# An encoder layer with dilated attention and a Fourier branch: the first head pair loaded into tiles that the last projection tile frees early, and three score steps between the last channel mixes

## The chip, the cores and the metric

The kernel runs as one program on the eight cores of one Trainium2 chip. Each core has its own five engines and its own part of the rows; no core reads what another writes. The time is that of the device for one execution, and the slowest core sets it. All times are in microseconds (us) unless marked otherwise. PE is the matrix engine (its loads of the stationary operand are listed as PEld), DVE the vector engine, ACT the scalar engine, POOL the general engine, and SP the engine that here only issues DMAs; POOL issues a few as well.

## The reference

Two sequences of 4096 and 2048 rows go through the same layer. Cut to what matters:

```python
def encoder_layer(x, norm_g, w_in, q_g, k_g, rel_bias, w_four, w_out):
    h = rmsnorm(x, norm_g)
    proj = h @ w_in
    q, k, v, g_attn, u, g_four = jnp.split(
        proj, [D_ATTN, 2 * D_ATTN, 3 * D_ATTN, 4 * D_ATTN, 4 * D_ATTN + D_FOURIER], axis=-1)
    q = rmsnorm(q.reshape(B, S, N_ATTN_HEADS, HEAD_DIM), q_g)
    k = rmsnorm(k.reshape(B, S, N_ATTN_HEADS, HEAD_DIM), k_g)
    ...
    for window, dil in PATTERNS:          # ((128, 1), (512, 4), (2048, 16))
        o, l = dilated_window_attention(q, k, v, rel_bias, window, dil)
    ...
    attn = (outs merged by softmax of their denominators) * jax.nn.silu(g_attn)
    mixed = jnp.fft.fftn(u by groups, axes=(1, 3), norm="ortho").real
    four = jnp.einsum('bsgc,gce->bsge', mixed, w_four).reshape(B, S, D_FOURIER)
    four = four * jax.nn.silu(g_four)
    return x + jnp.concatenate([attn, four], axis=-1) @ w_out
```

The width is 1024; there are 12 attention heads of 64 and 4 Fourier groups of 64. Every query of a pattern sees up to 64 keys on each side, at distances that are multiples of the dilation, with a bias by distance.

## The kernel before

A core owns 832 rows of one sequence and runs three blocks one after the other: the projection (`project`), the attention (`attention`) and the combination with the output product (`combine`). What one block hands to the next goes through scratch tensors in device memory: `k`, `q`, `v`, the gate rows (`gate`), the Fourier rows (`four`), and the lines of bias (`line`).

**Projection.** The rows come in tiles of 128, one tile to a job. The last seven jobs are the core's own rows; they make queries, gates and the end of the Fourier branch. A job multiplies its rows by up to four chunks of weight columns, `product(j, c)`: chunk 0 (512 columns of queries), chunk 1 (256 of queries, 256 of gates), chunk 2 (512 of gates) and chunk 3 (256 of Fourier gates). The last job takes them in the order 0, 1, 2, 3. Operands are split in a high and a low part, so each product is three matrix products. All weights lie in one pair of tiles, `w_hi` and `w_lo`, and the rows in two pairs, `x_hi` and `x_lo`, by the parity of the job. In the own jobs PE also does pieces of the Fourier branch after each chunk: "first", "second" (with the tables `second`) and last the seven channel mixes ("mix"), one for each tile of own rows. Mixes 0 and 1 stand after chunk 2 of the last job, mixes 2 to 6 after chunk 3. ACT copies the even mixes out of their bank and DVE the odd ones; SP stores each (`keep_four`). The heads of a job are turned on PE, copied by ACT (`heads_out`) to `heads_t`, and stored by SP (`store_heads`); the gate rows are stored by `store_rows`.

**Attention.** It goes through six pairs of heads, each with three dilations, 16, 4 and 1 in this order, and four steps to a dilation (three and a half for the last). A step q is: PE multiplies queries by keys (`score`), DVE adds the bias and finds the least (`add_bias`), ACT takes exponents (`exponents`), PE turns the result (`turn_p`), ACT and DVE each copy one half (`copy_half`), PE weighs the values (`weigh`), and ACT or DVE copies the output (`copy_o`). POOL prepares: it clears tiles, packs queries and keys for a dilation (`pack`), and adds mask and bias line (`fill_bias`). SP loads keys, queries, bias lines (`a_raw`), masks and values. `score` needs POOL's packing and the keys; `weigh` needs the values.

Every engine has its own queue of instructions, in the order in which the code is written, and waits on semaphores. The tiles of the attention are taken from the memory that the projection gives back, from the same start. So what the attention writes first lies over the projection's weights, and its queues begin by waiting until that memory and those banks are free:

```python
        core.products_done = [(mm_done[3], JOBS), (x_squared, JOBS)]
...
            for products, n in core.products_done:
                sp.wait_ge(products, n)
            load_keys(0)
            sp.wait_ge(*core.queries_stored)
            load_queries(0)
```

POOL begins with the same wait. DVE waits for all stores of the projection (`queries_stored`, `rows_stored`) and for all its banks, clears its tiles, and takes the bias of steps 0 to 2. PE waits for the banks, multiplies the scores of steps 0 to 2, and goes on with `turn_p(0)`. SP loads the values of a dilation only when the projection's stores have landed and POOL has cleared the tiles they go to.

## Time and profile before

| what | value |
|---|---|
| time, median of 2 runs | 1080.53 us (1079.97 to 1081.08) |
| the profiled execution's own time | 1077.57 us |
| spans of its cores | 1056.8 to 1075.6 us; core 3 is the longest, core 1 has 1075.1 |
| PE busy on core 1 | 982.5 us (91%), 8506 matrix instructions |
| DVE, ACT, POOL busy on core 1 | 441.8 (41%), 439.7 (41%), 175.8 us (16%) |
| moved by core 1's DMAs | 175.96 MB, mean 164 GB/s |

The time of an execution is a little over the longest span, as the span runs from a core's first instruction to its last. PE's busy time counts matrix instructions as they lie, so it says where PE is at work and not how well. The granted clock is PE's, as a share of 2.4 GHz; it has two levels, and a mean between 0.50 and 1.00 is a mix of the two. Which engine sets the pace in one stretch is read from that stretch, with the chain of waits: it starts at the last instruction and goes back at each step to what released it. Line numbers are those of the kernel before.

### The profile page before, as it was taken

Reading aid. Unit: us, or ns where it says so; the run is one execution under the profiler, and the core shown is the slowest. Engines: PE = TensorE matmul, PEld = TensorE weight load, DVE = VectorE, ACT = ScalarE, POOL = GpSimd, SP = SyncE. Lnnn points to the kernel's source line nnn. Section 1 sums busy time; section 2 is a strip of 40 time slices with the busy share of each in tenths; the row PEclk is TensorE's granted clock in tenths of the full one; section 3 lists DMA queues with packets and bytes.
Section 4 is the critical chain, followed back from the end, with each engine's and each line's share of the span. In section 5 each row is a group of like instructions: output and inputs, shape, how many; then the busy total and the mean of one; then the engine's idle time right before and its main releaser. Section 6 shows DMA issues by size and latency. Waiting matters only on the chain. (4 is left out here: it accounts for less than half of the span.)

```text
span 1075.1 us, 21036 instructions; the slowest of 8 cores (1056.8 to 1075.6 us)
## 1 busy us (share of the span) xinstructions
PE 982.5 (91%) x8506; PEld 830.7 (77%) x8506; DVE 441.8 (41%) x1376; ACT 439.7 (41%) x980; POOL 175.8 (16%) x238
## 2 busy tenths in 40 slices
PE   4999999999999999999899899996789887866998
PEld 2888888888888888888677689885677766754786
DVE  4622313222323132324644421113567656647761
ACT  5533322333233233324654442123577656744330
POOL 0000000000000000000133331204465654520000
PEclk9999999999999999999899997876799989987899
DMA  7665464553553443446876664317888768657652
GB/s 228 179 156 160 99 154 120 146 141 99 157 154 94 133 114 126 129 112 177 239 220 226 203 178 136 101 52 220 204 234 213 225 199 233 172 148 232 200 167 68
DMA packets 131804, 175.96 MB, mean 164 GB/s; under 512 B 12027, under 2 KB 95035, under 8 KB 131708
## 3 DMA queue, kind: packets, MB, share of 16 engines
q1 hardware_dynamic: 124796, 153.65, 51.6%
q0 software_dynamic: 6912, 20.98, 6.8%
q8 instruction: 67, 1.10, 0.5%
q14 instruction: 29, 0.24, 0.1%
HBM read 123.69 MB, written 50.91 MB: 162 GB/s over the span
## 5 line engine op out<-in xcount | busy, mean ns | idle before, releaser
L573 PE MATMUL p_ps<-p_w_hi,p_x_hi 128*128 128x512 f32 (+1 forms) x1016 | 376.2, 370 | 19.6 <-DVE p_w_lo L915 18.3
L573 PE MATMUL p_ps<-p_w_lo,p_x_hi 128*128 128x512 f32 (+1 forms) x1016 | 369.3, 363 | 0.0
L573 PE MATMUL p_ps<-p_w_hi,p_x_lo 128*128 128x512 f32 (+1 forms) x1016 | 368.9, 363 | 0.0
L573 PEld LDWEIGHTS p_ps<-p_w_hi,p_x_hi 128*128 128x128 f32 x1016 | 197.2, 194 | 55.0 <-issue 21.6
L573 PEld LDWEIGHTS p_ps<-p_w_hi,p_x_lo 128*128 128x128 f32 x1016 | 196.4, 193 | 29.9
L573 PEld LDWEIGHTS p_ps<-p_w_lo,p_x_hi 128*128 128x128 f32 x1016 | 197.2, 194 | 27.5
L1366 ACT ACTIVATE a_p<-a_p,a_o 128x192 f32<-128x192 f32 (+1 forms) x276 | 102.2, 441 | 52.9 <-DVE a_o L1410 52.8
L715 ACT ACTIVATE p_head_rows<-p_ps 128x512 f32<-128x512 f32 (+1 forms) x58 | 28.4, 490 | 207.1 <-PE p_ps L573 207.1
L878 DVE TENSOR_REDUCE p_sums<-p_head_rows 128x12 f32<-128x768 f32 x30 | 28.6, 953 | 187.2 <-ACT p_head_rows L715 186.9
L865 DVE TENSOR_TENSOR p_x_lo<-p_x_t,p_x_hi 128x1024 fp32r<-128x1024 f32 x39 | 47.7, 1222 | 131.7 <-ACT p_x_hi L702 131.5
L377 POOL DMA_DIRECT2D p_f_rows<-scratch_u x32 | 16.4, 523 | 514.7 <-DMA scratch_u<-p_u 491.6
L757 ACT ACTIVATE p_rows<-p_ps,p_rstd 128x512 f32<-128x512 f32 (+1 forms) x66 | 36.9, 570 | 142.6 <-PE p_ps L573 78.6
L1410 DVE CUSTOM_DVE_ANT_0 a_p<-a_ps_s,a_bias 128x192 f32<-128x192 f32 (+1 forms) x276 | 80.7, 348 | 26.0 <-PE a_ps_s L1303 13.3
L1339 PE MATMUL a_ps_o<-a_v_low,a_p_t 128*64 128x65 f32 x1440 | 73.0, 228 | 6.6 <-DMA a_v_high<-scratch_v 5.9
L1339 PEld LDWEIGHTS a_ps_o<-a_v_low,a_p_t 128*64 128x64 f32 x1440 | 61.8, 141 | 9.9 <-DMA a_v_high<-scratch_v 6.1
L1419 DVE COPY a_p_t<-a_ps_t 128x512 f32<-128x512 f32 x72 | 48.2, 669 | 49.8 <-PE a_ps_t L1321 48.4
L1321 PEld LDWEIGHTS a_ps_t<-ident,a_p 64*128 64x128 f32 (+2 forms) x1104 | 43.3, 138 | 28.6 <-issue 23.3
L1321 PE MATMUL a_ps_t<-ident,a_p 64*128 64x64 f32 (+2 forms) x1104 | 54.3, 238 | 11.2 <-issue 8.7
L1303 PE MATMUL a_ps_s<-a_k,a_q_packed 64*64 64x180 f32 (+1 forms) x768 | 45.4, 361 | 17.1 <-issue 8.7
L1561 PE MATMUL out_ps_y<-out_w_hi,out_m_hi 128*128 128x512 f32 x112 | 47.1, 420 | 6.1 <-DVE out_m_lo L1659 6.1
L1244 POOL TENSOR_TENSOR a_bias<-a_mask,a_raw 128x180 f32<-128x180 f32 (+2 forms) x36 | 35.1, 995 | 88.1 <-DMA a_raw<-scratch_line 88.1
L1339 PE MATMUL a_ps_o<-a_v_high,a_p_t 128*64 128x65 f32 x768 | 49.2, 229 | 0.2 <-issue 0.2
(124 smaller groups left out, 1173.0 us busy)
## 6 DMA issues: line engine op xcount, KB each, us to landing
p_x_t<-x_t SPq DMA_DIRECT2D x39, 512.0 KB, 4.7
p_x_rows<-x_rows SPq DMA_DIRECT2D x39, 512.0 KB, 5.8
p_stage<-w_in SPq DMA_DIRECT2D x20, 512.0 KB, 8.2
a_k<-scratch_k SPq DMA_DIRECT2D x24, 360.0 KB, 5.4
scratch_k<-p_head_rows SPq DMA_DIRECT2D x22, 384.0 KB, 3.5
out_o<-scratch_o SPq DMA_DIRECT2D x21, 396.0 KB, 6.4
scratch_g<-p_g_out POOLq DMA_DIRECT2D x32, 256.0 KB, 3.0
a_v_low<-scratch_v SPq DMA_DIRECT2D x12, 520.0 KB
```

The costliest lines, as they stand in the source:

```text
L573: ins = pe.matmul(bank(c, j)[:, 0:WIDTH[c]], a[s][:, k, :], b[:, k, chunk(c)], start=(k == 0 and n == 0), stop=(k == KC - 1 and n == 2))
L757: act.activation(out, have, ACT.Silu if is_own(j) else ACT.Copy, scale=rstd[j % 2][:, NH:]).then_inc(taken[c], 1)
L865: dve.tensor_tensor(x_lo[s][:].rearrange("p k n -> p (k n)"), x_t[s][:], x_hi[s][:].bitcast(F32).rearrange("p k n -> p (k n)"), ALU.subtra ...
L878: link(dve.tensor_reduce(sums[:], squares.rearrange("p (h w) -> p h w", w=HD), AX.X, ALU.add))
L1244: ins = pool.tensor_tensor(bias[:, e, at].rearrange("p (m n) -> p m n", n=n), past, have, ALU.add)
L1303: ins = pe.matmul(ps_s[q % 2][e][half * HD:(half + 1) * HD, 2 * P * i:2 * P * i + u.w], query, u.keys(k_t[rows], k_4[rows], k_1[rows], hal ...
L1321: ins = pe.transpose(ps_t[half][0:keys.stop - keys.start, at:at + HD], p[q % RING][rows, i, e, keys], core.ident[rows, rows])
L1339: ins = pe.matmul(ps_o[q % 2][cols, i * VW + e * (HD + 1):i * VW + (e + 1) * (HD + 1)], p_t[half][q % TURNED][:, part, i, e, :], values[d] ...
L1366: ins = act.activation(at, at, ACT.Exp, bias=o[d][:, u.u, LOW_AT + e:LOW_AT + e + 1], scale=-1.0)
L1410: dve.tensor_tensor_reduce(p[q % RING][:, i, e, PAD:PAD + u.w], ps_s[q % 2][e][:, 2 * P * i:2 * P * i + u.w], bias[:, e, u.bias_at:u.bias_ ...
L1419: dve.tensor_copy(p_t[1][q % TURNED][:, :, 0:n].rearrange("p t i e c -> p t (i e c)"), ps_t[1][:].rearrange("p (t c) -> p t c", t=2)[:, :, ...
L1561: ins = pe.matmul(ps_y[2 * s + c][:], a[s][:, k, :], b[:, k, c * BANK:(c + 1) * BANK], start=(k == 0 and n == 0), stop=(k == KC - 1 and n ...
```

## The change

The weights of each chunk, and the rows of each parity, get tiles of their own, and are put in memory in the order in which the last job is done with them: chunks 1, 2 and 0, the rows of the job before the last, then the Fourier tables, chunk 3, and the last job's rows. The attention's tiles follow in an order such that keys, queries, bias lines, mask, bias and the values of dilation 16 lie over what is free by then.

So the waits at the start of the attention are taken apart. SP waits for the last job's chunk 0 and for the store of the heads of the job before, loads 768 of the first pair's 832 query columns, the keys, the bias lines of all three dilations, both masks, and (once POOL has cleared their tiles) the values of dilation 16. Only then come the stores of the last heads and of all seven mixes and the last gate rows. The last 64 query columns don't come from device memory: POOL copies them from `heads_t`. PE multiplies the first three score steps between the mixes 2 to 6, and ACT and DVE copy those mixes between their work on these steps. The wait for all stores moves to the first `copy_half` on ACT and DVE, and on POOL behind the packing of dilation 16.

The diff, cut to its core (places that only follow the new names are left out; DVE's `copy_half` gets the same lines as ACT's, and the mixes' stores leave the loop over jobs):

```diff
-        w_hi, w_lo = sb("w_hi", [P, KC, COLS], F32R), sb("w_lo", [P, KC, COLS], F32R)
+        w_hi, w_lo, x_hi, x_lo = {}, {}, {}, {}
+        last = (JOBS - 1) % 2
+
+        def split_tiles(to_hi, to_lo, name, i, n):
+            to_hi[i], to_lo[i] = (sb(f"{name}_{part}{i}", [P, KC, n], F32R) for part in ("hi", "lo"))
+
+        for c in (1, 2, 0):
+            split_tiles(w_hi, w_lo, "w", c, WIDTH[c])
+        split_tiles(x_hi, x_lo, "x", 1 - last, P)
-        x_hi, x_lo = ([sb(f"{n}{i}", [P, KC, P], F32R) for i in range(2)] for n in ("x_hi", "x_lo"))
+        first_hi, first_lo, first = sb("first_hi", [P, P], F32R), sb("first_lo", [P, P], F32R), sb("first", [P, P])
+        second = sb("second", [P, RADIX, 2 * NJ])
+        split_tiles(w_hi, w_lo, "w", 3, WIDTH[3])
+        split_tiles(x_hi, x_lo, "x", last, P)
...
-            core.store_last = store_last
+            def store_last_heads():
+                store_heads(JOBS - 1)
+                for kind, o in FILL[OWN_TILES - 1, 2]:
+                    keep_four(o)
+
+            core.store_last, core.store_last_heads = store_last, store_last_heads
...
-        core.products_done = [(mm_done[3], JOBS), (x_squared, JOBS)]
-        core.banks_empty = ([(taken[c], take_steps[c] * n_full) for c in range(3)] + [(taken[3], JOBS), (turned_out, n_full)]
-                            + [(mix_out[i], len(range(i, OWN_TILES, 2))) for i in range(2)])
+        core.first_chunk_used = (mm_done[0], n_full)
+        core.rows_read = [(lo_done, JOBS), (x_squared, JOBS)]
+        core.tables_read = (f_done, K_PIECES)
+        core.products_done = (mm_done[3], JOBS)
+        core.score_banks_empty = [(taken[c], take_steps[c] * n_full) for c in range(3)] + [(taken[3], JOBS)]
+        core.turn_banks_empty = (turned_out, n_full)
+        core.mix_banks_empty = [(mix_out[i], len(range(i, OWN_TILES, 2))) for i in range(2)]
+        core.heads_before_stored = (heads_stored, 16 * (n_full - 1))
+        core.values_stored = [(rows_stored[i], 16 * stores_before(number(FIRST_OWN), i)) for i in range(2)]
+        core.last_heads = heads_t
...
+                    if is_own(j) and (j, c) != (JOBS - 1, 3):
                         for kind, i in FILL.get((j - FIRST_OWN, c), ()):
                             transform(kind, i)
+            core.mix = lambda i: transform("mix", i)
...
-                    if c == 2 or (c == 3 and j == JOBS - 1):
+                    if c == 2:
...
+            core.mixed_by_act = lambda i: empty(act, copy, 0, "mix", i)
...
-                for c in (2, 3) if j == JOBS - 1 else (2,):
-                    fill(dve, dve.tensor_copy, split_piece, 1, j, c)
+                fill(dve, dve.tensor_copy, split_piece, 1, j, 2)
+            core.mixed_by_dve = lambda i: empty(dve, dve.tensor_copy, 1, "mix", i)
...
+Q_TAIL = OWN_AT[-1] + OWN_NEW[-1]
...
-        k_t, k_4, k_1 = sb("k", [P, WIN]), sb("k_4", [P, 4, KEYS_4]), sb("k_1", [P, KEYS_1])
+        k_t = sb("k", [P, WIN])
...
-        v_low = [sb(f"v_low{d}", [P, frames[d], VW]) for d in range(n_d)]
-        v_high = [sb(f"v_high{d}", [P, frames[d], VW]) for d in range(n_d - 1)] + [v_low[-1]]
-        o = [sb(f"o{d}", [P, GROUP, OW]) for d in range(n_d)]
+        v_low, v_high = [sb("v_low0", [P, frames[0], VW])], [sb("v_high0", [P, frames[0], VW])]
         p = [sb(f"p{i}", [P, STEP, 2, PAD + KB[1]]) for i in range(RING)]
+        o = [sb("o0", [P, GROUP, OW])]
         p_t = [[sb(f"p_t{half}{i}", [P, 2, STEP, 2, HD]) for i in range(TURNED)] for half in range(2)]
+        k_4, k_1 = sb("k_4", [P, 4, KEYS_4]), sb("k_1", [P, KEYS_1])
+        for d in range(1, n_d):
+            o.append(sb(f"o{d}", [P, GROUP, OW]))
+            v_low.append(sb(f"v_low{d}", [P, frames[d], VW]))
+            v_high.append(sb(f"v_high{d}", [P, frames[d], VW]) if d < n_d - 1 else v_low[d])
...
-            for products, n in core.products_done:
-                sp.wait_ge(products, n)
+            sp.wait_ge(*core.first_chunk_used)
+            sp.wait_ge(*core.heads_before_stored)
+            sp.dma_start(q_t[0][:, 0:Q_TAIL], dram["q"][:, 0, 0:Q_TAIL]).then_inc(q_in[0], 16)
             load_keys(0)
-            sp.wait_ge(*core.queries_stored)
-            load_queries(0)
-            load_bias(0, 0)
+            for d in range(n_d):
+                load_bias(0, d)
+            for read, n in core.rows_read:
+                sp.wait_ge(read, n)
             n = BIAS_AT[DILS[1]]
             sp.dma_start(mask[:, 0:n], io["c_mask"][:, 0:n]).then_inc(mask_in[0], 16)
+            sp.dma_start(mask[:, n:], io["c_mask"][:, n:]).then_inc(mask_in[1], 16)
+            for rows_stored, n in core.values_stored:
+                sp.wait_ge(rows_stored, n)
+            sp.wait_ge(high_cleared[0], 2)
+            load_values(0, 0)
+            core.store_last_heads()
             core.store_last()
-            sp.dma_start(mask[:, n:], io["c_mask"][:, n:]).then_inc(mask_in[1], 16)
-            for d in range(n_d):
-                if d:
-                    load_bias(0, d)
-                if d == 0:
-                    for rows_stored, n in core.rows_stored:
-                        sp.wait_ge(rows_stored, n)
-                sp.wait_ge(high_cleared[d], 2 if d == 0 else 1)
+            for rows_stored, n in (core.queries_stored, *core.rows_stored):
+                sp.wait_ge(rows_stored, n)
+            for d in range(1, n_d):
+                sp.wait_ge(high_cleared[d], 1)
                 load_values(0, d)
...
-            for products, n in core.products_done:
-                pool.wait_ge(products, n)
+            pool.wait_ge(*core.first_chunk_used)
             for dil in DILS[:2]:
                 pool.memset(q_packed[dil][:], 0.0).then_inc(padded, 1)
             pool.wait_ge(padded, 2)
+            for read, n in core.rows_read:
+                pool.wait_ge(read, n)
+            pool.wait_ge(*core.tables_read)
+            pool.memset(v_low[0][:, LANES // 2:, :], 0.0).then_inc(high_cleared[0], 1)
+            pool.memset(v_high[0][:], 0.0).then_inc(high_cleared[0], 1)
+            pool.wait_ge(mask_in[0], 16)
+            fill_bias(0, 0)
+            pool.wait_ge(*core.turn_banks_empty)
+            pool.tensor_copy(q_t[0][:, Q_TAIL:], core.last_heads[:, 0, OWN_NEW[-1]:]).then_inc(tail_copied, 1)
+            pool.wait_ge(tail_copied, 1)
             pack(0, 0)
+            for rows_stored, n in (core.queries_stored, *core.rows_stored):
+                pool.wait_ge(rows_stored, n)
+            pool.memset(v_high[1][:], 0.0).then_inc(high_cleared[1], 1)
+            pool.memset(v_low[2][:, FRAMES_1 - 1, :], 0.0).then_inc(high_cleared[2], 1)
             for pair in range(PAIRS):
                 for d in range(n_d):
-                    if pair == 0 and d < 2:
+                    if pair == 0 and d == 1:
                         pool.wait_ge(mask_in[d], 16)
                     if pair + d:
                         pack(pair, d)
-                    fill_bias(pair, d)
-                    if pair == 0 and d == 0:
-
-                        for rows_stored, n in (core.queries_stored, *core.rows_stored):
-                            pool.wait_ge(rows_stored, n)
-                        pool.memset(v_low[0][:, LANES // 2:, :], 0.0).then_inc(high_cleared[0], 1)
-                        pool.memset(v_high[0][:], 0.0).then_inc(high_cleared[0], 1)
-                        pool.memset(v_high[1][:], 0.0).then_inc(high_cleared[1], 1)
-                        pool.memset(v_low[2][:, FRAMES_1 - 1, :], 0.0).then_inc(high_cleared[2], 1)
+                        fill_bias(pair, d)
...
+                if q == 0:
+                    for emptied, n in core.mix_banks_empty:
+                        pe.wait_ge(emptied, n)
...
-            for emptied, n in core.banks_empty:
+            for emptied, n in core.score_banks_empty[:-1]:
                 pe.wait_ge(emptied, n)
-            for q in range(3):
-                score(q)
+            score(0)
+            core.mix(2)
+            core.mix(3)
+            pe.wait_ge(*core.score_banks_empty[-1])
+            score(1)
+            core.mix(4)
+            core.mix(5)
+            score(2)
+            core.mix(6)
             turn_p(0)
...
             def copy_half(q):
...
+                if q == 0:
+                    for rows_stored, count in (core.queries_stored, *core.rows_stored):
+                        act.wait_ge(rows_stored, count)
...
+                core.mixed_by_act(2 * q + 2)
                 exponents(q)
...
-            for rows_stored, n in (core.queries_stored, *core.rows_stored):
-                dve.wait_ge(rows_stored, n)
-            for emptied, n in core.banks_empty:
-                dve.wait_ge(emptied, n)
+            dve.wait_ge(*core.products_done)
+            dve.wait_ge(*core.turn_banks_empty)
             for i in range(RING):
                 dve.memset(p[i][:, :, :, 0:PAD], 0.0).then_inc(cleared, 1)
             for half in range(2):
                 dve.memset(ps_t[half][:], 0.0).then_inc(cleared, 1)
-            for q in range(3):
-                add_bias(q)
+            add_bias(0)
+            core.mixed_by_dve(3)
+            add_bias(1)
+            core.mixed_by_dve(5)
+            add_bias(2)
             copy_half(0)
```

PE, from the last rows of the last product on (p_ps_f are the banks of the mixes, a_ps_s those of the scores, a_ps_t those of the turned steps). Before:

```order
L573 MATMUL p_ps<-p_w_lo,p_x_hi 128x256
L573 MATMUL p_ps<-p_w_hi,p_x_lo 128x256
L629 MATMUL p_ps_f<-p_chan_w,p_y_t 128x128 x20
L1281 UNCONDITIONAL_BRANCH
L1303 MATMUL a_ps_s<-a_k,a_q_packed 64x180 x24
```

In the change:

```order
L590 MATMUL p_ps<-p_w_lo,p_x_hi 128x256
L590 MATMUL p_ps<-p_w_hi,p_x_lo 128x256
L1315 UNCONDITIONAL_BRANCH
L1337 MATMUL a_ps_s<-a_k,a_q_packed 64x180 x8
L646 MATMUL p_ps_f<-p_chan_w,p_y_t 128x128 x8
L1337 MATMUL a_ps_s<-a_k,a_q_packed 64x180 x8
L646 MATMUL p_ps_f<-p_chan_w,p_y_t 128x128 x8
L1337 MATMUL a_ps_s<-a_k,a_q_packed 64x180 x8
L646 MATMUL p_ps_f<-p_chan_w,p_y_t 128x128 x4
L1355 MATMUL a_ps_t<-ident,a_p 128x64 x2
```

The three score steps, 24 instructions behind the mixes, now stand in eights ahead of mix 2, mix 4 and mix 6.

SP, after the store of the heads of the job before the last (scratch_four takes the mixes, scratch_q the last heads, a_k, a_q, a_raw, a_mask and a_v_low are loads of the first pair). Before:

```order
L474 DMA scratch_four<-p_u 128x256 [waits p_mix_out0]
L474 DMA scratch_four<-p_u 128x256 [waits p_mix_out1]
L458 DMA scratch_q<-p_head_rows 768x1x64 [waits p_turned_out]
L1117 UNCONDITIONAL_BRANCH
L1126 DMA a_k<-scratch_k 128x720 [waits p_x_squared,p_mm_done3]
L1126 DMA a_k<-scratch_k 128x720 x3
L1120 DMA a_q<-scratch_q 128x832 [waits p_heads_stored]
L1136 DMA a_raw<-scratch_line 64x2x180 x2
L1154 DMA a_mask<-c_mask 128x180
L474 DMA scratch_four<-p_g_out 128x256 [waits p_mix_out0]
```

In the change:

```order
L1142 UNCONDITIONAL_BRANCH
L1174 DMA a_q<-scratch_q 128x768 [waits p_heads_stored,p_mm_done0]
L1151 DMA a_k<-scratch_k 128x720 x4
L1161 DMA a_raw<-scratch_line 64x2x180 x2
L1161 DMA a_raw<-scratch_line 64x2x192 x4
L1181 DMA a_mask<-c_mask 128x180 [waits p_x_squared,p_lo_done]
L1182 DMA a_mask<-c_mask 128x960
L1165 DMA a_v_low<-scratch_v 128x1040 [waits a_high_cleared0,p_rows_stored1,p_rows_stored0]
L1165 DMA a_v_high<-scratch_v 52x1040
L1165 DMA a_v_low<-scratch_v 64x1040
L1165 DMA a_v_high<-scratch_v 116x1040
L467 DMA scratch_q<-p_head_rows 768x1x64 [waits p_turned_out]
```

Loads of the first pair that followed the last product now precede every store of the last job, which begin at the last row shown.

POOL, at the start of the attention (a_q_packed are packed queries, a_bias the bias tile; the copies from a_k pack keys). Before:

```order
L1222 COPY a_q_packed<-a_q 128x2x2x52 [waits a_q_in0,a_padded]
L1222 COPY a_q_packed<-a_q 128x2x2x52 x3
L1244 ISA
L1244 TENSOR_TENSOR a_bias<-a_mask,a_raw 128x180 [waits a_raw_in0,a_mask_in0]
L1244 TENSOR_TENSOR a_bias<-a_mask,a_raw 128x180
L1272 MEMSET a_v_low 128x1040 [waits p_four_kept0,p_rows_stored1,p_four_kept1,p_rows_stored0,p_heads_stored]
L1273 MEMSET a_v_high 128x2080
L1274 MEMSET a_v_high 128x1040
L1275 MEMSET a_v_low 128x130
```

In the change:

```order
L1291 MEMSET a_v_low 128x1040 [waits p_x_squared,p_f_done,p_lo_done,a_padded]
L1292 MEMSET a_v_high 128x2080
L1273 ISA
L1273 TENSOR_TENSOR a_bias<-a_mask,a_raw 128x180 [waits a_raw_in0,a_mask_in0]
L1273 TENSOR_TENSOR a_bias<-a_mask,a_raw 128x180
L1296 COPY a_q<-p_head_rows 128x64 [waits p_turned_out]
L1251 COPY a_q_packed<-a_q 128x2x2x52 [waits a_q_in0,a_tail_copied]
L1251 COPY a_q_packed<-a_q 128x2x2x52 x3
L1301 MEMSET a_v_high 128x1040 [waits p_four_kept0,p_rows_stored1,p_four_kept1,p_rows_stored0,p_heads_stored]
L1302 MEMSET a_v_low 128x130
```

The clears of the first values and the first bias moved ahead of the packing of dilation 16; the wait for the stores stands behind it, now ahead of the second values' clear.

## Rows read from the trace of the kernel before

**Rows 1.** Spans (us) and mean granted clock of three of the eight cores.

```profile
core 1: 1075.1 us, clock 0.942
...
core 3: 1075.6 us, clock 0.943
...
core 5: 1069.2 us, clock 0.944
```

**Rows 2.** Busy time by stretch on core 1: engines, clock, DMA share, GB/s.

```profile
715.00:720.00 5.00, 5.00 (x17) 4.21 (x18) 3.16 (x14) 1.58 (x3) 0.00 (x0) 0.59 0.00 0
...
733.00:758.00 25.00, 10.06 (x129) 7.48 (x128) 8.44 (x41) 9.41 (x22) 11.30 (x15) 0.56 0.84 211
735.00:740.00 5.00, 2.12 (x28) 2.01 (x32) 0.01 (x1) 0.09 (x1) 2.73 (x6) 0.62 0.98 320
...
755.00:760.00 5.00, 1.90 (x34) 1.90 (x36) 0.00 (x0) 0.00 (x0) 1.12 (x2) 0.50 0.80 153
...
766.00:960.00 194.00, 166.78 (x4142) 143.20 (x4138) 128.12 (x607) 135.43 (x355) 101.50 (x112) 0.96 0.75 203
```

**Rows 3.** Chain of waits on core 1: start, length, what.

```profile
735.86 3.87 DMA scratch_gate<-p_rows
...
744.42 13.63 DMA a_v_high<-scratch_v
...
758.10 3.74 PE a_ps_o L1339 x64
...
765.31 2.02 PE a_ps_o L1339 x64
```

**Rows 4.** Timeline of PE on core 1.

```profile
728.38 4.63 PE L629 MATMUL p_ps_f<-p_chan_w,p_y_t 128*128 128x128 f32 x40
...
748.40 2.76 PE L1303 MATMUL a_ps_s<-a_k,a_q_packed 64*64 64x180 f32 x32
751.09 1.12 PE L1321 MATMUL a_ps_t<-ident,a_p 64*128 64x64 f32 x16
...
761.77 1.11 PE L1321 MATMUL a_ps_t<-ident,a_p 64*128 64x64 f32 x16
...
782.82 1.45 PE L1303 MATMUL a_ps_s<-a_k,a_q_packed 64*64 64x180 f32 x32
```

**Rows 5.** Timeline of SP's queue on core 1.

```profile
703.21 0.52 SPq L458 DMA_DIRECT2D scratch_q<-p_head_rows  x1
...
749.36 8.74 SPq L1140 DMA_DIRECT2D a_v_low<-scratch_v  x2
```

**Rows 6.** Tile scratch_q on core 1, 725 to 729: one store.

```profile
DMA to landing us min/median/max: 2.5/2.5/2.5
```

**Rows 7.** DMA of core 1 from 728 to 760.

```profile
DMA packets 4716, 6.85 MB, mean 214 GB/s; under 512 B 945, under 2 KB 3073, under 8 KB 4714
```

**Rows 8.** Timeline of POOL on core 1.

```profile
737.21 1.94 POOL L1222 COPY a_q_packed<-a_q 128x208 f32<-128x208 f32 x4 [6.77 <-DMA a_q<-scratch_q]
...
742.91 0.95 POOL L1274 MEMSET a_v_high<- 128x1040 f32 x1
...
746.55 2.02 POOL L1230 COPY a_q_packed<-a_q 128x256 f32<-128x256 f32 x4
```

**Rows 9.** Timelines of ACT and DVE on core 1.

```profile
725.66 0.87 ACT L737 ACTIVATE p_head_rows<-p_ps_t 128x512 f32<-128x512 f32 x2
...
739.99 1.09 DVE L1433 MEMSET a_p<- 128x256 f32 x4 [7.42 <-DMA scratch_gate<-p_rows]
...
742.12 0.33 DVE L1410 CUSTOM_DVE_ANT_0 a_p<-a_ps_s,a_bias 128x180 f32<-128x180 f32 x1
```

**Rows 10.** Timeline of PE on core 3.

```profile
729.39 4.63 PE L629 MATMUL p_ps_f<-p_chan_w,p_y_t 128*128 128x128 f32 x40
...
766.90 1.11 PE L1321 MATMUL a_ps_t<-ident,a_p 64*128 64x64 f32 x16
```

**Rows 11.** Chain of waits on core 3.

```profile
737.24 6.03 DMA scratch_gate<-p_rows
```

21 lines of the change are left out of this document (9 added, 12 removed).

## The prediction

> **What bounds the kernel now.** Spans come first [rows 1]: core 3 (1075.6 us) and core 1 (1075.1) decide the profiled execution, which took 1077.57, 1.97 over the longest span; core 5 is 5.9 behind core 1. I work on core 1 and check core 3. Then the busy time by stretches [rows 2]: from 766 to 960 PE is busy 166.78 of 194 us at a granted clock of 0.96, so the attention is PE's own time. Just ahead of it, from 733 to 758, PE is busy 10.06 of 25 us at 0.56, near the lower of its two levels (0.50, 1.2 GHz). This seam is the only stretch the change touches. The chain of waits names what ends last in it [rows 3]: the store of the last gate rows, issued at 735.86, lands after 3.87 us, and a load of values issued at 744.42 takes 13.63 more. PE's own rows give the length to recompute [rows 4]: the last product ends where the mixes begin, 728.38, and the first two weighing steps end where the next transposes begin, 761.77. I call these 33.4 us the seam.
>
> **The change, part by part.**
>
> *Tiles.* Weights in four tiles, and tiles at other places, leave the count and shape of every product and split as it was: 0 us.
>
> *Early loads.* SP stands free once it has stored the heads of the tile before (issued 703.21, 0.52 long) [rows 5]. With the 2.5 us that a like store took to land [rows 6] the first loads start near 706.3. By their shapes they are keys 1.47 MB, queries 0.39, lines 0.58, masks 0.58, which makes 3.0 MB, and the values of dilation 16, 360 rows of 4160 B or 1.5 MB: 4.5 of the 6.85 MB that the seam moves now [rows 7]. The DMA share from 715 to 720 is 0.00, while 735 to 740 moved 320 GB/s and 755 to 760 only 153 [rows 2]. So the 3.0 MB take 9 to 20 us and are there between 716 and 726; all 4.5 are there by 721 to 736. The scores want the first part at 728.4, the weighing wants the values at about 747. The cover is the last tile's products: 0 us. If it were short, every late us would count in full.
>
> *POOL's early work.* Its clears and the first bias leave the seam. New is a copy of 64 query columns, which no row shows; the nearest is one piece of the query packing, 1.94/4 = 0.49 [rows 8]. It can't gain, so 0 to 0.5; I take 0.3, as it moves a third of the columns. It waits for ACT's copy of the turned heads, over at 726.53 (725.66 + 0.87) [rows 9]. With a first packed piece, the first score can start at 727.4, a us before the product ends. The cover is that product: 0 us.
>
> *Scores between the mixes.* The five mixes take 4.63; two score steps took 1.45 at the full clock (32 matmuls at 782.82) [rows 4], so three take 2.18. The last mix then ends at 728.38 + 4.63 + 2.18 = 735.2, where it ended at 733.0. DVE keeps up: its clears ran 2.13 us (739.99 to 742.12) [rows 9] and now start at the product's end, so the first bias add ends near 731.7 and its copy of mix 3 near 732.1, ahead of mix 5 at 732.7. What is queued behind DVE's bias adds are just those copies, and PE waits for them; this is covered by 0.6 us.
>
> *The last stores.* ACT copies the last mix (0.4), SP issues its rows (0.5), and the gate store goes out at 736.2: 0.3 later than now, as SP issued its stores in one late row before. Its landing has no row for this state: 2.5 us for a smaller store into an idle queue [rows 6], 3.87 on core 1 at a DMA share of 0.98 [rows 2, 3], 6.03 on core 3 [rows 11]. The loads that filled the queues are gone by then, so I go near the first: 3.0, with 2.5 and 6.0 kept as ends. All stores are home at 739.2; call this moment T. It was 739.7: the gain doesn't lie here.
>
> The rows show a like store at 2.5 us in an idle queue and one at 3.87 in a full one. The Trainium skill (DMA: Bandwidth & Descriptors, Latency and other measured facts) has the fixed part of a DMA as mostly the round trip to memory, 0.2 us on average and 2 us at high load. By it, an estimate from that page, a good us of the loaded landing would go; the sum by it would be that of the lower end, and by the full queue's row it would be 1.4 us worse than at 2.5.
>
> *After T.* Now 22.0 us pass from T to the seam's end: clears on POOL and DVE, three bias adds, a third score, and the load of values. In the change the copies of the first transposed step wait for T (ACT and DVE, with the next bias add queued behind), and POOL's second clears. PE's side is short: copy 0.7, transposes 1.1, one score 1.4, ready by T + 3.2. POOL is later: its clear of the second values through the packing of keys and queries for dilation 4 ran from 742.91 to 748.57, 5.7 us [rows 8], so the fifth score starts at T + 0.2 + 5.7 = 745.1. Then, at the lower clock, one score step 1.38 (half of 2.76), transposes 1.07 and two weighing steps 3.67 (758.10 to 761.77) [rows 4]: 751.2. So POOL's packing takes the place of the values as the last wait. The rest of the values is issued by T + 2 and used two rounds later, over 15 us on, against a load of 13.63 at its worst [rows 3].
>
> *Sum.* Core 1: 761.77 - 751.2 = 10.6. Core 3: its product ends at 729.39, so with the same 22.8 its seam ends at 752.2 instead of 766.90 [rows 10], 14.7 less. Spans: core 1 1064.5, core 3 1060.9; core 5 stays under 1064.5 with any gain over 4.7. The profiled execution would take 1064.5 + 1.97 = 1066.5. The median of the runs shown, 1080.53, lies 2.96 over that execution, so the forecast for a median is 1069.5, a gain of 1.0%.
>
> The clock is the other unknown. After the gap of now, PE's matmuls to 760 show a granted clock of 0.50 [rows 2]; the same two weighing steps took 2.02 us at 765.31, at the full clock [rows 3]. I keep the lower one. At the full clock the last three terms are 3.4 instead of 6.1: 2.7 us better.
>
> **Rivals.**
> (a) *Stores land no sooner.* The landing stays at 3.87 to 6.0. For: other cores may be loading then. Against: the core's own loads are gone. T moves 0.9 to 3.0: 1070.4 to 1072.5. I count its upper part, over 1071.5, here.
> (b) *The head of the interleaving waits.* The first pieces of lines and masks are late, POOL's bias stands ahead of its packing, and PE stops at the first score with all mixes and stores behind. At 153 GB/s the loads are there by 726; half that rate makes it some 19 us later. For: the values took 13.63 us in the seam [rows 3]. Against: the DMA share at 715 is 0.00. A price of 3 to 6 us: 1072.5 to 1075.5.
> (c) *Given back in the attention.* Loads for the second pair now start some 10 us sooner but among other stores; the stage is event driven, so a later load costs what it is late. Half of the gain: 1075 to 1078. The PE share there, 166.78 of 194 [rows 2], speaks against more.
> (d) *Slower.* SP's queue. Two value loads of small rows held SP for 8.74 us when some dozen loads stood ahead [rows 5]. In the change all last stores stand behind fifteen loads on SP. It is slower from the point where SP is held past 736.2 + 10.6 = 746.8; then stores, T and all after it come late, say 1081 to 1090. The loads would have to go at 110 GB/s over 40 us, under the slowest row (153). Over 2% slower, at 1102, it would need SP held to 768.
> (e) *The change doesn't do what it says:* the last stores still gate the transposed copies, so early loads buy nothing before T. This is already in the sum: T moves by 0.5 only. The whole gain rests on what no longer follows T. Were the stores' landing and POOL's packing both at their worst, (a) holds.
> (f) *More.* The full clock after T and a 2.5 us landing: 1066; with a faster run than the median, 1064.
>
> **How the numbers follow.** Chances: the forecast's own band, 1066 to 1071.5, 0.56; (a) 0.16; (b) 0.12; (c) 0.07; (d) 0.03; below 1066 (f) 0.06. Runs of the kernel before spread over 3.5 us (1077.57 to 1081.08), so each end gets about 1.7. The range takes in the forecast, (a), (b) and (f): 1064 to 1076. Faster than 2% (about what a measurement of this kernel can tell from no change) means under 1058.9, 21.6 us less, more than the 15 us that PE idles from 733 to 758: 0.02. Slower than 2%: 0.01. Within 2%: 0.97.
>
> **What would show it.** In the profile after: DMA busy from about 706, idle again near 735; the first score within 0.5 us of the last product's end; mixes and scores without gaps, the last mix about 6.8 us after that product; the gate store landing in about 3 us; the fifth score released by POOL's packing about 6 us after T; the weighing with no wait for values; the seam near 22.8 us on each core. The prediction is wrong if the weighing still waits for a load, if PE stops at the first score, or if the time from the seam's end to the end of the span grows.

## Result and profile after

The changed kernel takes 1066.49 us against 1076.91 for the kernel before, medians of runs side by side. The ratio is 0.9897, 95% interval 0.9869 to 0.9924; timed again later it was 0.9904 (0.9866 to 0.9942). The medians count every run, also the 4 of 16 and the 1 of 15 in which some cores ran at a lower clock and the time was longer; the ratios, here and below, leave such runs out. The forecast was 1069.5, made against a median of 1080.53: as a difference, 11.0 us were forecast; 10.4 came by the medians, 11.1 by the ratio. The profiled execution took 1065.5.

The spans, which answer to [rows 1]. Core 6 is now the longest; cores 1 and 3 are no longer ahead of the rest.

```profile
core 1: 1045.4 us, clock 0.959
...
core 3: 1058.1 us, clock 0.952
...
core 6: 1063.7 us, clock 0.955
```

The timeline of PE on core 6 from the last product on, which answers to [rows 4]: start, length, line, tiles, count, and the idle time ahead with what ended it. L1337 are scores, L646 mixes, L1355 transposes.

```profile
723.25 0.84 PE L1337 MATMUL a_ps_s<-a_k,a_q_packed 64*64 64x180 f32 x16
724.02 2.05 PE L646 MATMUL p_ps_f<-p_chan_w,p_y_t 128*128 128x128 f32 x16
...
729.53 1.16 PE L646 MATMUL p_ps_f<-p_chan_w,p_y_t 128*128 128x128 f32 x8
730.62 0.69 PE L1355 MATMUL a_ps_t<-ident,a_p 64*128 64x64 f32 x16
735.75 1.12 PE L1355 MATMUL a_ps_t<-ident,a_p 64*128 64x64 f32 x16 [4.44 <-DVE a_p_t L1470]
736.79 1.48 PE L1337 MATMUL a_ps_s<-a_k,a_q_packed 64*64 64x180 f32 x16
740.52 1.55 PE L1337 MATMUL a_ps_s<-a_k,a_q_packed 64*64 64x192 f32 x16 [2.26 <-POOL a_q_packed L1259]
742.01 1.12 PE L1355 MATMUL a_ps_t<-ident,a_p 64*128 64x64 f32 x16
746.05 0.70 PE L1355 MATMUL a_ps_t<-ident,a_p 64*128 64x64 f32 x16
```

The first score starts where the last product ends (723.3), and the seam ends at 746.05: 22.7 us, where core 1 had 33.4 [rows 4]. Two waits are left in it, 4.44 us for the copies that wait for the last stores, and 2.26 us for POOL.

The chain of waits on core 6, which answers to [rows 3]: the gate store takes 2.90 us instead of 3.87, no load of values stands in the chain, and POOL's packing does.

```profile
731.72 2.90 DMA scratch_gate<-p_rows
...
738.43 2.05 POOL a_q_packed L1259 x4
...
743.13 2.99 PE a_ps_o L1376 x64
```

SP's queue on core 6, which answers to [rows 5]. The first load goes out 2.6 us after the store of heads that it waited for, and two loads of small rows hold SP for 1.00 us instead of 8.74 (0.99 to 2.52 on the eight cores).

```profile
698.15 0.53 SPq L467 DMA_DIRECT2D scratch_q<-p_head_rows  x1
701.29 0.32 SPq L1174 DMA_DIRECT2D a_q<-scratch_q  x1
...
736.77 1.00 SPq L1165 DMA_DIRECT2D a_v_low<-scratch_v  x2
```

POOL on core 6, which answers to [rows 8]. The copy of the query tail takes 0.24 us; what follows the stores is a clear at 734.81 and the packing, to 740.47.

```profile
721.39 0.24 POOL L1296 COPY a_q<-p_head_rows 128x64 f32<-128x64 f32 x1 [6.83 <-ACT p_head_rows L755]
...
734.81 0.96 POOL L1301 MEMSET a_v_high<- 128x1040 f32 x1 [11.13 <-DMA scratch_gate<-p_rows]
...
738.43 2.04 POOL L1259 COPY a_q_packed<-a_q 128x256 f32<-128x256 f32 x4
```

Busy time by stretch on core 6, which answers to [rows 2]; behind the engines stand the granted clock, the DMA share and GB/s. The loads fill the queues while the last tile is multiplied (0.97), and their share is down to 0.38 when the gate store goes out.

```profile
705.00:710.00 5.00, 5.00 (x37) 5.00 (x36) 0.57 (x4) 1.81 (x5) 0.00 (x0) 0.77 0.97 269
710.00:715.00 5.00, 5.00 (x15) 4.04 (x15) 3.94 (x12) 1.50 (x2) 3.83 (x4) 0.55 0.76 186
...
730.00:735.00 5.00, 1.31 (x23) 1.04 (x21) 0.91 (x9) 1.86 (x6) 0.19 (x1) 1.00 0.38 92
735.00:740.00 5.00, 2.52 (x32) 1.74 (x32) 2.44 (x10) 2.33 (x6) 5.00 (x7) 0.50 0.58 157
740.00:745.00 5.00, 4.47 (x68) 3.66 (x70) 1.80 (x9) 1.60 (x5) 5.00 (x6) 0.50 0.87 221
```

### The profile page after: what moved, and what is told of

Its sections match the earlier page's. It is cut to its first block, busy times and chain, and to the rows that moved or that the text cites. A ratio compares the mean times of both kernels' runs of the same rounds, so it can differ in the third digit from the quotient of the medians.

```text
span 1063.7 us, 21042 instructions; the slowest of 8 cores (1045.4 to 1063.7 us)
## 1 busy us (share of the span) xinstructions
PE 975.1 (92%) x8506; PEld 824.5 (78%) x8506; DVE 443.4 (42%) x1376; ACT 441.0 (41%) x980; POOL 176.6 (17%) x239
## 4 chain that ended last, share of the span: by engine, by line
PE 79%; DMA 7%; DVE 5%; issue 4%; ACT 3%; SPq 2%; POOL 1%; ACTq 0%; POOLq 0%; DVEq 0%
PE p_ps L590 51%; PE out_ps_y L1613 7%; PE a_ps_o L1376 6%; PE a_ps_s L1337 5%; PE a_ps_t L1355 4%; PE p_ps_f L634 3%; DMA p_stage<-w_in 3%; PE p_ps_t L604 2%; DVE p_w_lo L934 2%; DVE p_x_lo L884 1%; PE p_ps_f L618 1%; ACT p_x_hi L720 1%; DMA scratch_o<-a_o 1%; DMA a_raw<-scratch_line 1%; DMA scratch_g<-p_g_out 1%
## 5 line engine op out<-in xcount | busy, mean ns | idle before, releaser
L590 PE MATMUL p_ps<-p_w_hi,p_x_hi 128*128 128x512 f32 (+1 forms) x1016 | 374.3, 368 | 19.7 <-DVE p_w_lo L934 18.3
L1376 PE MATMUL a_ps_o<-a_v_low,a_p_t 128*64 128x65 f32 x1440 | 75.9, 233 | 1.0 <-issue 1.0
L1376 PEld LDWEIGHTS a_ps_o<-a_v_low,a_p_t 128*64 128x64 f32 x1440 | 64.2, 146 | 5.6 <-issue 2.9
L1355 PE MATMUL a_ps_t<-ident,a_p 64*128 64x64 f32 (+3 forms) x1104 | 53.1, 235 | 12.5 <-issue 7.0
L1355 PEld LDWEIGHTS a_ps_t<-ident,a_p 64*128 64x128 f32 (+2 forms) x1104 | 42.2, 136 | 26.8 <-issue 23.2
L1376 PE MATMUL a_ps_o<-a_v_high,a_p_t 128*64 128x65 f32 x768 | 51.6, 235 | 3.5 <-issue 3.5
L1337 PE MATMUL a_ps_s<-a_k,a_q_packed 64*64 64x180 f32 (+1 forms) x768 | 42.7, 342 | 10.9 <-issue 8.1
L1421 ACT ACTIVATE a_p_t<-a_ps_t 128x512 f32<-128x512 f32 x72 | 41.0, 570 | 24.3 <-PE a_ps_t L1355 21.7
```

Source lines behind the costliest of these rows:

```text
L590: ins = pe.matmul(bank(c, j)[:, 0:WIDTH[c]], a[s][:, k, :], b[c][:, k, :], start=(k == 0 and n == 0), stop=(k == KC - 1 and n == 2))
L1337: ins = pe.matmul(ps_s[q % 2][e][half * HD:(half + 1) * HD, 2 * P * i:2 * P * i + u.w], query, u.keys(k_t[rows], k_4[rows], k_1[rows], hal ...
L1355: ins = pe.transpose(ps_t[half][0:keys.stop - keys.start, at:at + HD], p[q % RING][rows, i, e, keys], core.ident[rows, rows])
L1376: ins = pe.matmul(ps_o[q % 2][cols, i * VW + e * (HD + 1):i * VW + (e + 1) * (HD + 1)], p_t[half][q % TURNED][:, part, i, e, :], values[d] ...
L1421: act.activation(p_t[0][q % TURNED][:, :, 0:n].rearrange("p t i e c -> p t (i e c)"), ps_t[0][:].rearrange("p (t c) -> p t c", t=2)[:, :, ...
```

## Experiments

For each kernel I took from its profile, on all eight cores, the seam (end of the last product to the end of two weighing steps) and the rest (from there to the end of the span). The seams of the changed kernel lie within 0.4 us of each other (22.4 to 22.7), those before within 5; the rest varies by some 10 us between cores of one kernel (302 to 313 before), so a mean of it is good to 1 or 2 us. Ratios less than 0.003 apart can't be told from each other by these intervals, so most edits are judged by the seam.

| kernel | seam, mean | rest, mean | ratio to before, 95% interval |
|---|---|---|---|
| before | 34.3 | 307.0 | 1 |
| changed | 22.6 | 310.3 | 0.9897 (0.9869 to 0.9924) |
| changed, second time | 22.6 | 307.9 | 0.9904 (0.9866 to 0.9942) |
| copies free of the stores | 22.9 | 307.0 | 0.9900 (0.9873 to 0.9927) |
| POOL packs first | 19.4 | 310.5 | 0.9882 (0.9852 to 0.9911) |
| both | 15.0 | 312.6 | 0.9882 (0.9861 to 0.9902) |
| both, early biases | 15.1 | 315.4 | 0.9863 (0.9830 to 0.9897) |
| both, early biases, late keys | 15.1 | 314.7 | 0.9878 (0.9845 to 0.9911) |
| both, short keys (most of the second pair's keys left out) | 14.6 | 305.8 | 0.9811 (0.9758 to 0.9864) |
| changed, not interleaved | 19.8 | 309.7 | 0.9881 (0.9860 to 0.9902) |
| both, not interleaved | 17.7 | 307.1 | 0.9840 (0.9812 to 0.9868) |
| the same, clears and one bias early | 17.3 | 308.2 | 0.9848 (0.9797 to 0.9899) |
| changed, values late | 30.0 | 310.2 | 0.9957 (0.9928 to 0.9986) |

**What waits last behind the stores.** The first edit, in ACT's and DVE's copy_half; the tiles written there (p_t) lie where x and small tables lay, which no store reads:

```diff
-                if q == 0:
-                    for rows_stored, count in (core.queries_stored, *core.rows_stored):
-                        act.wait_ge(rows_stored, count)
```

> The changed kernel, but the first copies of transposed steps (ACT and DVE, copy_half(0)) no longer wait for the last stores; the tiles that they write lie where no store reads. POOL's clears and its packing for dilation 4 stay behind the stores. Theory A (behind T, the moment at which the stores are home, POOL's packing is the last wait: T + 0.2 + 5.7): the second transposes and the fourth score go some 3 us earlier, the fifth score still starts 5.8 us after T, so the seam (last product's end to the end of two weighing steps) stays at 22.6, give or take 0.7, and the time at that of the changed kernel, 0.990 of before. Theory B (what bounds is PE's own idle time of 4.4 us ahead of the second transposes): the seam falls to about 18.2 and the time to 0.986.

The seam stayed at 22.9. PE on core 6 of this kernel:

```profile
740.87 0.69 PE L1355 MATMUL a_ps_t<-ident,a_p 64*128 64x64 f32 x16 [1.72 <-ACT a_p_t L1418]
741.49 0.98 PE L1337 MATMUL a_ps_s<-a_k,a_q_packed 64*64 64x180 f32 x16
748.53 1.56 PE L1337 MATMUL a_ps_s<-a_k,a_q_packed 64*64 64x192 f32 x16 [6.06 <-POOL a_q_packed L1259]
```

The 4.44 us gap ahead of the transposes has shrunk to 1.72, and the wait for POOL has grown from 2.26 to 6.06: theory A. A visible gap was worth nothing, as POOL stood behind it.

The second edit, in POOL:

```diff
             pack(0, 0)
-            for rows_stored, n in (core.queries_stored, *core.rows_stored):
+            pool.wait_ge(*core.queries_stored)
+            pack(0, 1)
+            for rows_stored, n in core.rows_stored:
                 pool.wait_ge(rows_stored, n)
```

> The changed kernel, but POOL packs keys and queries for dilation 4 ahead of the wait for the gate rows, as soon as the query store has landed; its second clears stay behind T. The copies of transposed steps still wait for T. Theory A (POOL's packing is the last wait behind T, and the copies are next): the fifth score follows the fourth without the 2.26 us that it waits now, so the seam is 20.4 and the time 0.2% under that of the changed kernel, 0.988 of before. Theory B (POOL lies off the path, T alone decides): seam 22.6, 0.990.

The seam fell by 3.2 us to 19.4, a us more than expected: the 2.26 us wait is gone, and part of the weighing ran at the full clock again (2.37 us for the two steps on core 6 instead of 2.99). Theory A.

With both edits, and DVE's fifth bias add waiting for the stores in their stead:

> Both edits of the two runs ahead: neither the copies nor POOL's packing wait for the last stores; only DVE's fifth bias add, POOL's second clears and the loads of the other values do. Theory A (two waits hang on T side by side, and each alone hides what the other gives): the seam loses the 4.4 us gap, the 2.3 us wait, and, as PE no longer rests, about 2 us of lower clock: seam about 14 to 15, 8 us less than the changed kernel, time 0.982 of before. Theory B (the single gains add up, with nothing from the clock): seam 20.4, time 0.988. Theory C (the gain of the seam is given back in the attention, since loads for the second pair start at the same time as before): seam 14 to 15, but the time from seam to end of span grows by as much, and the time stays near 0.988.

The seam fell to 15.0, as theory A said: two waits hung on the stores side by side. But the time stayed at 0.9882, and the rest rose to 312.6, 5.6 over before. For the end of the span theory C came nearest.

**Interleaving.** PE's order in the next kernel, with ACT and DVE to match:

```diff
-            score(0)
-            core.mix(2)
-            core.mix(3)
+            for i in range(2, OWN_TILES):
+                core.mix(i)
+            score(0)
...
```

> The changed kernel without its interleaving: PE multiplies the five mixes in a row and the three scores behind them; DVE and ACT empty the mixes ahead of the clears and bias adds. Everything else stays, the early loads too. Theory A (what counts is T and POOL's 5.7 us behind it): the mixes end 2.3 to 2.7 us sooner, the gate store goes out and lands as much sooner, and scores and bias adds still fit ahead of T plus 5.8: seam 20.0 to 20.4, time 0.987 to 0.988 of before, so the interleaving costs more than it gives. Theory B (the interleaving hides scores, clears and bias adds that would follow the mixes): the third bias add, its exponents and the copies come 2 us later: seam about 25, time 0.992.

The seam fell by 2.8 us to 19.8. On core 0, where the last product ended at 726.5, SP and POOL show why:

```profile
732.01 0.53 SPq L450 DMA_DIRECT2D scratch_gate<-p_rows  x1
...
735.18 0.96 POOL L1301 MEMSET a_v_high<- 128x1040 f32 x1 [8.33 <-DMA scratch_gate<-p_rows]
```

The gate store goes out 5.5 us after the product instead of 8.4 (731.72 less 723.3), POOL starts 8.7 after it instead of 11.5, and the scores still fit ahead. Behind the stores, interleaving costs more of the seam than it hides; in time, 0.9881 against 0.9897, the two can't be told apart. With the stores off the path it should be otherwise:

> The kernel in which neither copies nor POOL's packing wait for the stores, with the interleaving undone: five mixes, then three scores. Theory A (with T off the path, the seam is a chain of PE, DVE and ACT, which interleaving shortens): the third step's exponents end 10.8 us after the last product, the second transposes start at 11.3 instead of 9.7: seam 16.2 at the full clock to 18 at the lower one, 1.3 to 3 us longer than with interleaving (14.95). Theory B (interleaving costs what it cost behind T, 2.8 us): seam about 12.

So it was: 17.7, which is 2.7 us longer than with interleaving (15.0). PE on core 1 waits there for a copy on ACT, which stands in ACT's queue behind twelve exponents in a row (737.81 to 741.94):

```profile
739.49 0.69 PE L1358 MATMUL a_ps_t<-ident,a_p 64*128 64x64 f32 x16
742.52 1.12 PE L1358 MATMUL a_ps_t<-ident,a_p 64*128 64x64 f32 x16 [2.34 <-ACT a_p_t L1418]
```

Yet this kernel has a lower ratio than the one with the shorter seam, 0.9840 against 0.9882 (the intervals overlap by a little): its rest is 307.1 instead of 312.6.

**Where the shorter seam's gain went.** The rests above are of single profiles; the spans of all runs that a ratio counts say the same. Their mean over the eight cores, against the kernel before beside them, is 13.6 us less with both edits, where the seam lost 19.3 (34.3 less 15.0), and 17.7 less without interleaving, where the seam lost 16.6; each is good to about 1.5 us. So some 5 us are given back in the one kernel and none in the other.

PE's waits in the attention of the kernel with both edits are nearly all stalls without a releaser ("issue"): 25.8 us on the mean of the cores, 20.6 before, 21.7 in the changed kernel. They stand at the same places of the program on several cores, after some 109, 170 and 232 weighing matmuls. Core 1, the stretches behind the seam's end, and a stall within a weighing step:

```profile
743.10:748.10 5.00, 4.38 (x118) 3.68 (x116) 4.63 (x24) 4.49 (x13) 4.95 (x4) 1.00 1.05 278
748.10:753.10 5.00, 4.77 (x128) 4.09 (x123) 4.26 (x22) 4.36 (x13) 2.00 (x4) 1.00 1.05 358
753.10:758.10 5.00, 4.80 (x126) 4.26 (x126) 3.57 (x16) 3.90 (x11) 0.00 (x0) 1.00 0.98 285
...
762.31 0.48 PE L1379 MATMUL a_ps_o<-a_v_low,a_p_t 128*64 128x65 f32 x4 [4.09 <-issue]
```

For 15 us the DMA share is about 1.0, since keys of the second pair are sent into the loads of the remaining values. In the kernel without interleaving it is 0.55 to 0.91 in the 20 us behind the seam of core 1, and the stalls are 22.0 us. Two mends were tried. POOL's other biases ahead of the stores (POOL fills them right behind pack(0, 1)):

> The kernel in which neither copies nor POOL's packing wait for the stores, and POOL also fills the biases of dilations 4 and 1 ahead of its wait for the gate rows. In the run without this, the time from the seam's end to the end of the span was 312.6 us on the mean of the cores, 307.0 before, and PE waited 2.3 us for ACT, whose exponents had waited for POOL's bias at T + 1.1 to T + 3. Theory A (this bias is one half of what was given back): seam 14.4 to 15, rest 310, time 0.986. Theory B (all of it is from loads that now crowd, or from chance): rest 312 to 313, time 0.988.

The rest of 315.4 speaks for theory B, and the ratio of 0.9863 can't tell. Of the 2.3 us for ACT that I had blamed, 1.7 stood within the seam. And keys of the second pair later:

```diff
+                    if pair == 0:
+                        for d in range(1, n_d):
+                            sp.wait_ge(v_in[d], 16 * n_loads[d])
                     load_keys(pair + 1)
```

> As the run with the early biases, and SP sends the keys of the second pair only when the values of dilations 4 and 1 have landed. Theory A (PE's stalls without a releaser grow when the DMA queues are full: from 745 to 757 the DMA share was 1.0 on core 1, and PE stood 4.1 us within a weighing step): the DMA share in the ten us behind the seam falls under 0.9, PE's stalls without a releaser in the attention fall from 25.8 us towards the 21 of before, rest 307 to 309, time 0.984. Theory B (those stalls don't depend on the crowd): as without the later keys, within 1 us.

Theory A failed in this form: stalls 25.8, rest 314.7. On core 0 the DMA share was 0.78 in the second five us behind the seam, but 1.01 in the fourth: the crowd had only moved. So I took bytes away instead of moving them, from the kernel with both edits and without the early biases. It leaves out seven eighths of the second pair's keys, so it doesn't compute the layer:

```diff
+                    m = n // 8 if pair == 1 else n
-                    sp.dma_start(k_t[:, i * n:(i + 1) * n], dram["k"][:, pair, i * n:(i + 1) * n]).then_inc(k_in[i % 2], 16)
+                    sp.dma_start(k_t[:, i * n:i * n + m], dram["k"][:, pair, i * n:i * n + m]).then_inc(k_in[i % 2], 16)
```

> The interleaved kernel in which neither copies nor POOL's packing wait for the stores, but the keys of the second pair are loaded only in an eighth of their columns (1.3 of 1.5 MB are left out, so the second pair's scores are not those of the reference). In that kernel PE stands without a releaser at the same places of its program on several cores (after about 109, 170 and 232 weighing matmuls, some 62 apart), 2 to 4 us at the third, while the DMA share is 1.0 for ten us. Theory A (what PE lacks there comes through the same DMA queues, and the keys crowd it out): the DMA share behind the seam falls to 0.8 or less, the stall at 232 falls under 1 us on most cores, the idle time of PE in the first 30 us behind the seam from 4.4 to under 2 us. Theory B (PE is supplied at a rate of its own, and a short seam only takes its start away): stalls at 170 and 232 stay at 2 to 4 us.

```profile
729.20:734.20 5.00, 4.39 (x118) 3.70 (x118) 4.69 (x26) 4.53 (x13) 4.89 (x4) 1.00 1.03 269
734.20:739.20 5.00, 5.00 (x137) 4.35 (x133) 4.26 (x22) 4.36 (x13) 1.45 (x3) 1.00 0.82 230
739.20:744.20 5.00, 4.61 (x123) 3.98 (x118) 4.02 (x20) 4.22 (x12) 0.56 (x2) 1.00 0.87 225
...
744.61 0.28 PE L1380 MATMUL a_ps_o<-a_v_low,a_p_t 128*64 128x65 f32 x3 [0.80 <-issue]
```

On core 1 the DMA share is still 1.03 in the first five us behind the seam, then 0.82 and 0.87, not quite the 0.8 expected. The stall at 232 is 0.80 instead of 4.09 us; no core has one over 1.35 there, where it was 0.80 to 4.09. PE's idle time in the 30 us behind the seam falls from 4.4 to 1.7 us on the mean, the stalls without a releaser to 21.5 in the attention, as in the changed kernel, the rest to 305.8, and about the same seam gives 0.9811. The mean span, over three runs, lies 19.7 us under before, as much as the seam lost. That the crowd makes these stalls longer is shown by this.

What PE lacks there can be read from the traces. Instruction packets have queues of their own; from the page of the kernel with both edits, with packets, MB and share:

```profile
q8 instruction: 67, 1.10, 0.4%
```

These are 67 packets of 16,384 bytes. The trace has 17,338 instructions of PE on each core (nearly all of them matmuls and weight loads, the rest waits), so there is one packet for every 256. All 150 stalls without a releaser in the attention of this kernel, over the eight cores, stand at the same place of a block of 256 such instructions, give or take one; so do all 129 of the kernel before. And of the 126 stalls over 0.4 us, four in five ended 1.3 to 1.6 us after one of these packets had landed: the 4.09 us on core 1 last from 758.22 to 762.31, its packet from 759.75 to 760.97. So PE waits for its own next instructions, here and in the kernel before. Why a packet comes later in the crowd, no run shows.

**The values.** In the last experiment on the change itself, the values of dilation 16 go out behind the stores again:

```diff
-            load_values(0, 0)
             core.store_last_heads()
...
-            for d in range(1, n_d):
+            for d in range(n_d):
```

> The changed kernel, but the values of dilation 16 are loaded behind the last stores, as before, ahead of the other values; their tiles are still cleared early, and scores stay between the mixes. Theory A (POOL's packing and the load stand side by side behind T, and the load is a little longer): the first weighing starts 8.3 us after T now; a load that goes out 0.3 to 1.5 us after T and lands in 6 to 9 us among few others delays it by 0 to 2 us: seam 23 to 25, time 0.990 to 0.992 of before. Theory B (the load alone was what the change removed, 13.6 us as in the kernel before): seam 28 to 29, time 0.995. Theory C (POOL covers it): 22.6 and 0.990.

The seam went to 30.0, a us over theory B. My landing of 6 to 9 us was wrong. Chain, SP and PE on core 1:

```profile
744.61 13.27 DMA a_v_high<-scratch_v
...
746.11 10.05 SPq L1165 DMA_DIRECT2D a_v_low<-scratch_v  x2
...
757.92 0.48 PE L1372 MATMUL a_ps_o<-a_v_low,a_p_t 128*64 128x65 f32 x4 [6.33 <-DMA a_v_high<-scratch_v]
```

With eight loads of values and little else in the queue, the load still took 13.27 us and SP was still held for 10.05, as before [rows 3, 5]. The cost comes with these eight loads sent in a row, not with the dozen that stood ahead of them before, which I had taken for its cause. Undoing this part alone costs 7.4 of the seam's 11.7 us; no run splits the other 4.3.

**A last order.** Both edits, no interleaving, DVE's clears between its copies of mixes, and the bias of dilation 4 ahead of the stores:

> The kernel without interleaving in which neither copies nor POOL's packing wait for the stores (0.984 of before), with two more edits: DVE clears its tiles between the copies of the mixes, where it waits for PE, and POOL fills the bias of dilation 4 ahead of its wait for the gate rows. Theory A (the seam still counts in full): the first bias add goes 1 us earlier, the exponents of the third step, held by ACT, end 0.3 to 1 us earlier: seam 16.7 to 17.4 instead of 17.7, time 0.983 to 0.984. Theory B (any further shortening comes back as stalls of PE): same time, rest 307 or more longer by as much.

The seam is 17.3, the ratio 0.9848: no different from 0.9840. The two theories can't be told apart at this size. Its companion, the changed kernel once more:

> The changed kernel itself once more, to stand beside the run ahead on one chip. Theory A (the seam's loss of 11.7 us on each core reaches the end but for 1 or 2): 0.989 to 0.991 of before, seam 22.6. Theory B (3 us are given back on the mean, as the first profile of it could be read, rest 310.3 against 307.0): rest again 310 and 0.992.

The rest was 307.9 this time, so the 310.3 of the first profile was mostly chance. The mean span of the cores, over the eight runs that count, lies 10.3 us under before, where the seam lost 11.7.

## Why the prediction was right, point by point

- *Bound.* Right, as far as the runs show: what the change gained lies in the seam. The mean seam fell from 34.3 to 22.6 us on the eight cores; 22.8 was forecast, and each core of the changed kernel has 22.4 to 22.7.
- *Tiles, early loads, POOL early.* Right at 0 us. From the store of heads to the end of the last product 25.2 us passed on every core, as on five of the eight before. SP started 2.6 us after the store (2.5 taken), the DMA share was 0.74 to 1.08 from twenty to ten us ahead of the product's end, the tail copy took 0.24 (0.3 taken), and the first score waited for nothing.
- *Scores between the mixes.* Missed in size: the last mix ended 7.4 us after the product on every core, not 6.8. Two mixes in a row took 1.98 instead of 1.85, a score step 0.77 instead of 0.73; I had cut long rows into parts at no cost for the cut. What I did not weigh at all: that without these scores the stores would be home 2.8 us sooner.
- *Landing.* Right: 2.90 to 2.95 us on seven cores and 3.20 on core 3, against 3.0. T came 11.3 us after the product (731.72 and 2.90, less 723.3), not 10.8, all of it from the step above. On core 1 before it was 11.3 too (739.73 less 728.38): T did not move at all.
- *The rule weighed there.* The row shows 2.90 us at a DMA share of 0.38. The Trainium skill (DMA: Bandwidth & Descriptors, Latency and other measured facts) ties the fixed part of a DMA to the load of memory; by that rule the landing had to come nearer to the 2.5 us of the idle queue [rows 6] than to the 3.87 of the full one [rows 3], and the trace agrees with it. The core's own queues were emptier too, and no run tells the two apart.
- *After T.* POOL's packing was the last wait, as forecast: the fifth score starts 5.9 us after T (5.9 taken), and the first two experiments show that it was this and not the copies. From T to the seam's end 11.4 us passed, not 12.0: the two weighing steps took 2.99 instead of 3.67, as the clock returned within them. This is a part of rival (f), and it cancels what the interleaving took more. The seam's sum was right by two misses of opposite sign.
- *Values.* Right that they no longer end last, and, by the kernel that loads them late, that this is the largest part: 7.4 us.
- *Rivals.* (a), (b) and (d) did not occur: landing near 3 us, no stop at the first score, SP's longest hold 4.16 us, for six loads of bias lines, and 4.01 for the four stores of mixes, which it issued as they came. (c): 10.4 of the 11.7 us reached the median and 11.1 the ratio, so at most a us or two was given back, within chance. A longer rest was named as a sign of being wrong: it was 310.3 and 307.9 against 307.0, so a growth of a us or two is neither shown nor ruled out. The mechanism is real, as the kernel with both edits shows; there it is a seam of 15.0 that gives back, while the one of 17.7 without interleaving doesn't.
- *The time.* The 3.0 us between forecast and median lie in the kernel before, whose median was 1080.53 in the runs that I had and 1076.91 beside the changed kernel: 3.6 us, less the 0.6 by which the gain was smaller. By core the spans did not come as forecast. Core 1, which was to set the time with 1064.5 us, took 1045.4: its last product ended at 717.8, not 728.5, and its rest was 305.1, not 313.3. Core 6 took its place with 1063.7, by chance; what carried the forecast over is that the seam came down to the same length on every core.

## What to carry to other kernels

When several engines wait for one event, the longest gap in the timeline need not be the one that counts: taking the copies' 4.4 us away gave the seam nothing, POOL's 2.3 gave 3, both gave 7.6. Work that is put ahead of a store delays all that hangs on the store, so interleave only when the store is off the path; and even there the shorter seam bought no time here. And a stage shortened at its head starts its loads into those of the stage before: look at the DMA share there before counting the gain, as PE's own instructions come by DMA too.

## What the runs showed of the hardware

- Eight loads of values sent in a row into nearly empty queues: the fourth took 13.27 us to land, and the last two held SP for 10.05. In the changed kernel, with four of them sent some 20 us ahead, the first four held SP for 1.7 to 1.8 us in all and the second four for 1.8 to 3.4.
- PE's stalls without a releaser stand 256 of its instructions apart or a multiple of it, and end when a packet of 16,384 bytes of instructions has landed. They cost 20.6 us of the attention before the change, and single ones reach 4.09 us at a DMA share of 1.0.
- The products lose nothing to loads: from the store of heads to the end of the last product 25.15 to 25.21 us with them (26.58 on one core of the second profile), 25.15 to 26.60 before. The granted clock falls to 0.50 from 15 to 10 us ahead of the last product's end on all cores of both kernels, at a DMA share of 0.00 before (a part of it is the first row of [rows 2]) and of 0.85 to 1.08 after.
